# Gate products ahead of the merge's barrier, and a last tile in halves

**Profile.** How to read it: one execution, slowest core, us unless ns; L and a number is a source line. 1 busy time by engine, 2 the same in 40 slices (tenths; PEclk the granted TensorE clock), 3 DMA queues, 4 the chain that set the end, 5 groups by cost and what they waited for, 6 DMA issues and landing times.

```text
span 747.0 us, 10481 instructions; the slowest of 8 cores (744.8 to 747.0 us)
## 1 busy us (share of the span) xinstructions
PE 695.4 (93%) x3147; PEld 295.9 (40%) x3147; DVE 400.7 (54%) x428; ACT 418.6 (56%) x527; POOL 149.0 (20%) x120
## 2 busy tenths in 40 slices
PE   3568889999999999999999999999999999999992
PEld 0033334444444444333344444444444444444441
DVE  0054536677556555544462744754445565565567
ACT  1145689999999999999944224203222132232233
POOL 1056400001100000000033332570002223233234
PEclk9999999999999999999999999999999999999997
DMA  8999721201600000000036764534001122122214
GB/s 245 346 332 310 190 44 30 84 29 57 183 1 1 1 1 1 0 1 1 1 122 216 244 226 132 192 109 123 19 1 49 65 85 85 59 83 84 73 69 169
DMA packets 21271, 75.95 MB, mean 102 GB/s; under 512 B 2401, under 2 KB 4961, under 8 KB 19042
## 3 DMA queue, kind: packets, MB, share of 16 engines
q1 hardware_dynamic: 21218, 75.28, 31.3%
HBM read 64.52 MB, written 8.39 MB: 98 GB/s over the span
## 4 chain that ended last, share of the span: by engine, by line
PE 86%; DMA 6%; DVE 3%; issue 2%; SPq 1%; ACT 1%; POOL 1%; DVEq 0%; ACTq 0%; POOLq 0%
PE pb L865 18%; PE pb L800 17%; PE pb L773 17%; PE pb L1092 15%; PE pb L1099 7%; PE pb L1111 6%; DMA xst<-ctx_t 4%; PE pb L542 3%; DMA xst<-x_t 2%; PE pb L808 1%; DVE st L1148 1%; DVE rr L1144 1%; SPq L319 1%; POOL hxT L399 1%; PE pb L584 0%
## 5 line engine op out<-in xcount | busy, mean ns | idle before, releaser
L744 ACT ACTIVATE pt<-pb 128x1024 bf16<-128x1024 f32 x288 | 265.1, 1111 | 0.5 <-PE pb L773 0.3
L773 PE MATMUL pb<-qT,kT 128*128 128x512 bf16 x576 | 172.1, 381 | 1.1 <-DVE cqn L666 0.7
L800 PE MATMUL pb<-pt,Vaug 128*128 128x512 bf16 x576 | 171.5, 380 | 0.0
L823 DVE RECIPROCAL rden<-pb 64x512 f32<-64x512 f32 x32 | 107.4, 3355 | 78.9 <-PE pb L800 78.9
L865 PE MATMUL pb<-hxT,wbf 128*128 128x512 bf16 x640 | 138.3, 379 | 0.0
L1092 PE MATMUL pb<-hxT,wgt 128*128 128x512 bf16 x512 | 115.7, 379 | 1.9 <-DVE ycv L972 1.9
L865 PEld LDWEIGHTS pb<-hxT,wbf 128*128 128x128 bf16 x640 | 62.6, 98 | 75.5
L773 PEld LDWEIGHTS pb<-qT,kT 128*128 128x128 bf16 x576 | 56.1, 98 | 70.3 <-issue 3.6
L800 PEld LDWEIGHTS pb<-pt,Vaug 128*128 128x128 bf16 x576 | 47.9, 97 | 82.8 <-issue 56.6
L1063 ACT ACTIVATE sgc<-pb 128x512 f32<-128x512 f32 x32 | 19.1, 597 | 104.2 <-PE pb L1092 103.1
L1092 PEld LDWEIGHTS pb<-hxT,wgt 128*128 128x128 bf16 x512 | 50.0, 98 | 62.5 <-issue 2.3
(11 more groups left out here) (105 smaller groups left out, 616.2 us busy)
## 6 DMA issues: line engine op xcount, KB each, us to landing
wst<-w_blk SPq DMA_DIRECT2D x40, 512.0 KB, 5.5
wa<-w_ada SPq DMA_DIRECT2D x8, 1024.0 KB, 16.8
xst<-x_t SPq DMA_DIRECT2D x8, 1024.0 KB, 13.5
wst<-x SPq DMA_DIRECT2D x16, 512.0 KB, 3.3
out<-rr SPq DMA_DIRECT2D x15, 512.0 KB, 2.6
wst<-w_ada SPq DMA_DIRECT2D x8, 512.0 KB, 3.7
wst<-w_o SPq DMA_DIRECT2D x8, 512.0 KB, 3.5
kT<-krot SPq DMA_DIRECT2D x8, 256.0 KB, 8.3
```

The costliest lines, as they stand in the source:

```text
L744: act.activation(out=pt[i % 4][:], in_=Sps[i % 3][:], func=AF.Exp, scale=SM_SCALE).then_inc(s_exp, 1)
L773: ins = pe.matmul(Sps[i % 3][:, j * 512:(j + 1) * 512], lhsT=kT[:, h, kt * 128:(kt + 1) * 128], rhs=qT[:, qc, h, :], start=True, stop=True)
L800: ins = pe.matmul(acc(g), lhsT=Vaug[:, kt, vbase:vbase + 128], rhs=pt[i % 4][:, j * 512:(j + 1) * 512], start=(kt == 0), stop=(kt == 17))
L823: dve.reciprocal(out=rden[g % 2][nrow, :], in_=acc(g)[drow, :]).then_inc(s_ad, 1)
```

**Timings so far.**

| what | value |
|---|---|
| time, median of 3 runs | 748.38 us (fastest 747.89) |
| time of the profiled execution | 748.04 us |
| span of that execution, slowest core | 747.0 us (the eight cores: 744.8 to 747.0) |
| TensorE matmul busy | 695.4 us, 93% |
| VectorE / ScalarE / GpSimd busy | 400.7 / 418.6 / 149.0 us |
| mean granted TensorE clock, that core | 0.989 of full speed |
| shares of the chain of work that ended last | PE 86%, DMA 6%, DVE 3%, issue 2%, ACT 1% |

**Reference program.**

```python
    y_conv = (jax.nn.silu(gc) * bc * _short_conv(cc * xc, conv_w)) @ w_out_conv
    y_mla = (jax.nn.silu(gm) * att.reshape(att.shape[:2] + (D_MLA,))) @ w_out_mla
    merged = jax.nn.sigmoid(g_conv) * y_conv + jax.nn.sigmoid(g_mla) * y_mla
    return merged @ w_o
...
    x_new = _layer_norm(DEEPNORM_ALPHA * x + gate_x[:, None, :] * y_x, ln_g, ln_b)
```

**Change tried.** TensorE's merge is split into `gates` and `branches`, each with a semaphore of its own. The gate products of units 0 and 1 are issued ahead of `join_2`; a bank among the first eight waits for the reader of the stage before (`d1_out_count`). The order from unit 2 on is as it was. In the tail, the bias of tile 14 is added by VectorE in place of GpSimd. ScalarE scales the mean ahead of the tile and takes tile 15 in two halves; VectorE weights each half and adds its bias before it goes to the other.

```diff
@@ sync_3
             if t < 15:
-                sp.wait_ge(s_yp, 2 * t + 2 if t < 12 else 24 + t - 11)
+                if t < 14:
+                    sp.wait_ge(s_yp, 2 * t + 2 if t < 12 else 24 + t - 11)
+                else:
+                    sp.wait_ge(s_yz, 4)
                 sp.dma_start(out=out_d[t * 128:(t + 1) * 128, :], in_=rr[t % 4][:]).then_inc(s_out[t % 4], 16)
         for hf in range(2):
-            sp.wait_ge(s_yz, 5 + hf)
+            sp.wait_ge(s_yz, 6 + 2 * hf)
@@ gpsimd_3
-        for t in range(12, 15):
+        for t in range(12, 14):
             pool.wait_ge(s_yz, t - 11)
@@ scalar_3
-            act.activation(out=rr[s][:], in_=rr[s][:], func=AF.Identity, scale=mv[s][:, 3:4]).then_inc(s_yn, 1)
             act.activation(out=mv[s][:, 2:3], in_=mv[s][:, 0:1], func=AF.Identity, scale=mv[s][:, 3:4]).then_inc(s_yn, 1)
+            for cols in ((slice(0, D),) if t < 15 else (slice(0, 512), slice(512, D))):
+                act.activation(out=rr[s][:, cols], in_=rr[s][:, cols], func=AF.Identity,
+                               scale=mv[s][:, 3:4]).then_inc(s_yn, 1)
@@ tensor_3
+        def bank_free(use):
+            if use >= 8:
+                pe.wait_ge(*USES[use - 8])
+            else:
+                pe.wait_ge(*d1_out_count(72 + use))
+
+        def gates(m):
+            n, i = divmod(m, 8)
+            for t in range(2):
+                bank_free(FIRST["G", m] + t)
+                if n == 0:
+                    pe.wait_ge(*r_cast_count(8 + 2 * i + t))
+                for kc in range(8):
+                    ins = pe.matmul(gbank(m, t), lhsT=wgt[:, 2 * i + t, kc * 128:(kc + 1) * 128],
+                                    rhs=hxT[:, kc, n * 512:(n + 1) * 512], start=(kc == 0), stop=(kc == 7))
+                ins.then_inc(s_gtmm, 1)
+
+        def branches(m):
+            n, i = divmod(m, 8)
+            for t, wb, src in ((2, woc_bf, ycv), (3, wom_bf, attT)):
+                bank_free(FIRST["G", m] + t)
+                for j in range(4):
+                    ins = pe.matmul(gbank(m, t), lhsT=wb[:, j, i * 128:(i + 1) * 128],
+                                    rhs=src[:, j, n * 512:(n + 1) * 512], start=(j == 0), stop=(j == 3))
+                ins.then_inc(s_brmm, 1)
+
+        gates(0)
+        gates(1)
+        pe.wait_ge(*r_cast_count(7))
         join_2(pe)
         for what, m in UNITS:
             if what == "G":
...
+                if m >= 2:
+                    gates(m)
+                branches(m)
@@ vector_3
-        weight_last(15)
+        dve.wait_ge(s_yz, 3)
+        dve.tensor_tensor(out=rr[2][:], in0=rr[2][:], in1=lnb[:], op=ALU.add).then_inc(s_yz, 1)
         for hf in range(2):
-            dve.wait_ge(s_yz, 4)
             cols = slice(hf * 512, (hf + 1) * 512)
+            dve.wait_ge(s_yn, 8 + hf)
+            dve.scalar_tensor_tensor(out=rr[3][:, cols], in0=rr[3][:, cols], scalar=mv[3][:, 2:3], in1=lng[:, cols],
+                                     op0=ALU.subtract, op1=ALU.mult).then_inc(s_yz, 1)
+            dve.wait_ge(s_yz, 5 + 2 * hf)
             dve.tensor_tensor(out=rr[3][:, cols], in0=rr[3][:, cols], in1=lnb[:, cols], op=ALU.add).then_inc(s_yz, 1)
```

More of the change, by code:

```diff
@@ L146, in build_program @@
     s_d1d = sem("d1_by_dve")
-    s_gmrg = sem("merge_product")
+    s_gtmm = sem("gates_product")
+    s_brmm = sem("branches_product")
     s_sig = sem("gates_by_act")
@@ L1059, in scalar_3 @@
                 for t, dst in enumerate((sgc, sgl)):
-                    act.wait_ge(s_gmrg, 4 * m + t + 1)
+                    act.wait_ge(s_gtmm, 2 * m + t + 1)
                     if m >= 2:
@@ L1080, in tensor_3 @@
         join_2(pe)
         for what, m in UNITS:
-            r = FIRST[what, m]
             if what == "G":
[L1084 to L1101, removed]
+                if m >= 2:
+                    gates(m)
@@ L1102, in tensor_3 @@
+                branches(m)
             else:
                 n = m // 4
+                r = FIRST[what, m]
                 if m == 0:
@@ L1128, in vector_3 @@
                 for t, gate in ((2, sgc), (3, sgl)):
-                    dve.wait_ge(s_gmrg, 4 * m + t + 1)
+                    dve.wait_ge(s_brmm, 2 * m + t - 1)
                     dve.wait_ge(s_sig, 2 * m + t - 1)
```

**Forecast.** TensorE was taken to set the end in the merge, VectorE and ScalarE in the tail; 1.86 + 0.55 = 2.4 us off 748.38 gave 746.0 us, range 744.6 to 747.8.

**After the run.** New time over old: 0.9962, so close to no change.

The changed kernel took 745.84 us (median of 8 runs), the kernel before 748.44 us beside it. The ratio is 0.9962 with a 95% interval of 0.9952 to 0.9973, so 2.8 us less (2.0 to 3.6). The profiled execution took 745.04 us; its slowest core's span is 744.0 us (the eight cores: 742.2 to 744.0). Both medians count executions in a slower state of the chip (two of eight before, one of eight after), which the ratio leaves out, so the medians alone differ by 2.6 us.

The account below looks back on a forecast made before the run.

Parts of the forecast that it names:

- 1.86 us at the barrier: Before the merge: TensorE's idle time from 510.79 to 512.65 us, gate operands already there, expected to go entirely.
- 0.55 us in the tail: Tail: VectorE adds tile 14's bias itself, then four half operations, ending about 744.05 in place of 744.62 us.
- four gate products: At the barrier before the merge: the four early products last longer than the rest of the barrier, so 1.86 us goes.
- the banks of the first unit: At the merge's start: the two gates of the first unit need banks that are free earlier than ScalarE's last activation.
- the engine that frees the banks: At the barrier: ScalarE's activations free the gates' banks, the last beginning at 510.94 and taking 0.60 us.
- the four halves: Tail, after tile 14's bias ends about 741.05: four half operations of some 0.69 us with small gaps, to about 744.05.
- The danger that it named: Merge's 221 us: TensorE without its break gets a mean 8% lower clock, costing 18 us, about 766 us; chance 0.01.

**Why the prediction was right.**

The forecast was 746.0 us by a sum of two terms, 1.86 us at the barrier and 0.55 us in the tail; measured was 745.84 us, and the ratio gives 2.8 us where the sum has 2.4. The main cause is the one that it named: TensorE's idle time in front of the merge is gone. With the early gates alone, and the old tail, the kernel took 746.23 us against 748.48 us. The head, from the start of VectorE's last write of `ycv` to its residual of tile 11, shrank from 208.55 to 206.53 us on every core. The tail, from there to the end of the last bias, gave the smaller part, 0.71 us. Both mechanisms were forecast; both terms came out short, by 0.16 us each.

**The barrier, 1.86 us forecast, 2.02 us measured.** The forecast took the gap between the recorded end of one product and the start of the next. It left out that products in a stream start before the recorded end of the one ahead. The chain of waits of the kernel before, around the barrier:

```profile
511.71 0.70 DVE ycv L972
512.41 0.24 issue
512.65 3.61 PE pb L1092 x16
...
517.99 3.45 PE pb L1092 x16
```

The 16 matmuls behind the pause stand in the chain with 3.61 us, those of a later pair with 3.45 us: a stream goes on every 3.45 / 16 = 0.216 us, while the record of one matmul lasts 0.379 us, 0.16 us more. The row of these products in the kernel before has this mean, in ns, and the one pause in the merge:

```profile
L1092 PE MATMUL pb<-hxT,wgt 128*128 128x512 bf16 x512 | 115.7, 379 | 1.9 <-DVE ycv L972 1.9
```

So the time lost between the starts is the gap and this overlap, 1.86 + 0.16 = 2.02 us. After the change the chain goes from product to product, and the first gate starts 0.16 us ahead of the recorded end of the product before it. The ends of matmuls are modelled in this profile, but the head, which is read from starts on VectorE alone, lost the same 2.02 us. The Trainium skill ("TensorE: Matmul & The Clock Gate", part 2, "Step-by-step: what each phase is for") says that the drain of one matmul overlaps the fill of the next when they follow each other directly; the overlapping records of this case fit that, but do not measure the drain.

**The barrier is covered, and by more than it needs.** The forecast said that four gate products (two units with two of 8 matmuls each) outlast the rest of the barrier, and that the banks of the first unit are free early. Both held: no bank wait appears in the chain. It named ScalarE as the engine that frees the banks; in the code VectorE's products `v` free those of unit 0, and ScalarE those of unit 1. In the kernel after, the last of `v` had ended at about 506.4 us and the second of ScalarE's reads at 507.5, well ahead of the first early product at 510.04. With only the two products of unit 0 ahead of the barrier, the products otherwise in their old order and the old tail, the head was 206.53 us all the same and the time 746.75 us (ratio to before 0.9974, 0.9964 to 0.9983). So 3.45 us of early work cover the 2.0 us, and the order of the products has no part in the gain.

**The tail, 0.55 us forecast, 0.71 us measured.** The mechanism was right: the weighting of tile 15 took 2.53 us because GpSimd's bias of tile 14 ran beside it. With the early gates and tile 15 in halves, but that bias left to GpSimd, the first half took 2.43 us in place of 0.75 us, the tail was 24.68 us against 24.36 us before, and the time 746.63 us. The Trainium skill ("SBUF — State Buffer", "SBUF: two separate sides" and "Who interferes with whom") has a rule for it: a VectorE instruction with two inputs in SBUF (the memory in which the tiles lie) contends with a GpSimd instruction that reads SBUF, and whichever starts first keeps the other waiting for the whole of it. These rows agree that VectorE waits, but its wait was some 0.2 us shorter than the rest of GpSimd's record (2.43 − 0.75 = 1.68 us, where GpSimd ran on for 1.88 us); why is open.

The size was short by 0.16 us, because the forecast let the four halves start too late. It had them start 2.66 us behind the start of tile 14's weighting and last 3.0 us; they started 2.52 us behind it and lasted 3.0 us. The bias of tile 14 took 1.23 us where 1.3 was assumed, and the first half started 0.08 us before its recorded end. The last 0.02 us is rounding in the forecast.

**The halves, counted as part of the plan, cost time.** The forecast did not part the two edits of the tail. With the early gates and the bias moved, but tile 15 whole, the tail was 23.31 us, 1.04 us less than before, and the time 745.42 us (ratio 0.9957, 0.9943 to 0.9971); the halves give 0.33 us of it back. With VectorE busy on tile 14's bias until ScalarE's whole tile is done, an earlier first half frees nothing. By the rows, the two half weightings take 0.74 and 0.75 us where the whole takes 1.28 us, which makes 0.2 us, and the one more step that waits for its predecessor brings the other 0.1 us. By times alone the two versions can't be told apart, since their intervals overlap; the tails differ on all eight cores.

**The danger that it named did not come.** In the merge the granted clock of the slowest core's TensorE was 1.00 of full speed before and after, and its mean over the span 0.989 both times.

**What to carry to other kernels.**

Where an engine that sets the end idles at a barrier, look for its next work whose operands and buffers are ready by then, and put just as much ahead of the barrier as covers the wait; the gain is the gap in the trace plus the time by which records of products that follow each other overlap (here 1.86 + 0.16 us). One pair of products was enough here; the second added nothing. An instruction that takes twice its usual time is to be read together with what the neighbouring engine does in the same moment: here the move of one bias from a free engine to the busy one shortened the end by 1.04 us. Before an operation is split, ask who waits for its first half: here nobody did, and the split cost 0.33 us.

**What the runs showed of the hardware.**

The recorded duration of a VectorE operation holds the time in which it stands still behind GpSimd, so the wait does not show as idle time: the half weighting has 2.43 us beside GpSimd's bias and 0.75 us without it. The forecast guessed this from the 2.53 us of the whole weighting, and the runs show it.

It depends on where the operands lie, which the forecast did not ask. The weighting reads two tensors from SBUF. The residual is the same operation with the same shape, but has one of its two tensors in PSUM (`pb`), and the batch statistics read one tensor. In the kernel before each starts while GpSimd runs a bias (of tile 11 and of tile 13), and takes its usual time, 1.22 us the residual and 1.28 us the two halves of the statistics:

```profile
726.49 2.36 POOL L1043 TENSOR_TENSOR rr<-rr,lnb 128x1024 f32<-128x1024 f32 x1 [1.44 <-ACT rr L1051]
727.51 1.22 DVE L1144 SCALAR_TENSOR_TENSOR rr<-wst,pb 128x1024 f32<-128x1024 f32 x1
...
735.78 2.36 POOL L1046 TENSOR_TENSOR rr<-rr,lnb 128x1024 f32<-128x1024 f32 x1 [1.66 <-DVE rr L1119]
736.88 1.28 DVE L1148 BATCH_NORM_STATS2 st<-rr 128x6 f32<-128x512 f32 x2
```

So GpSimd's bias of tiles 12 and 13 costs VectorE nothing, while that of tile 14 fell on an operation with two SBUF operands that set the end.

The wait goes the other way too. Where GpSimd's bias starts while VectorE's write of `merged`, with two SBUF operands, is still running, it is the bias that takes longer, here 2.58 us (2.42 to 2.65 us in all such cases of the eight cores) in place of 2.34 to 2.37:

```profile
712.35 0.69 DVE L1135 TENSOR_TENSOR merged<-sgc,sgl 128x512 bf16<-128x512 f32 x1
712.67 2.58 POOL L1043 TENSOR_TENSOR rr<-rr,lnb 128x1024 f32<-128x1024 f32 x1 [1.44 <-ACT rr L1051]
```
